# Two column sets side by side behind each norm, with the weights' low parts moved into it

### What does this kernel compute?

```python
def _layer_norm(x, g, b):
    mu = mean(x); var = mean(square(x - mu))
    return (x - mu) * rsqrt(var + LN_EPS) * g + b

def _mixer(h, ...):
    proj = h @ w_in                       # 2048 -> 4312 columns ("in"; dq in a later projection)
    u, fq, fk, fv, ff, dq, ckv, iq, ik, iw = split(proj)
    y_ssm = _s5_mixer(u, lam_re, lam_im, log_dt, b_re, b_im, c_re, c_im, d_skip, glu_w, glu_b)
    y_fox = _fox_attention(fq, fk, fv, ff, f_bias)
    y_dsa = _dsa_attention(...)           # indexer-selected keys
    return concat(rms(y_ssm), rms(y_fox), rms(y_dsa)) @ w_out

def _conv_ffn(h, w_up, conv_w, conv_b, w_down):
    val, gate = split(causal_depthwise_conv(h @ w_up) + conv_b)   # 2048 -> 11264 ("up")
    return (silu(gate) * val) @ w_down

def reference(x, ...):
    h = _layer_norm(concat(meta_tokens, x), ln_in_g, ln_in_b)     # 272 tokens
    for l in range(2):
        h = _layer_norm(ALPHA * h + _mixer(h, ...), ln1_g[l], ln1_b[l])
        h = _layer_norm(ALPHA * h + _conv_ffn(h, ...), ln2_g[l], ln2_b[l])
    return h[:, 16:, :]
```

### What does the change do?

The first eight blocks of the in and of the up projection become two sets of 256 columns: for k 0 to 7 both sets take each k in turn, then set 0 goes through k 8 to 15, then set 1. The host lays out these blocks in that order. The casts of blocks 4 to 7 stand on ScalarE inside the norm, behind chunks 3, 4, 6 and 7, and their low parts on VectorE likewise. The norm shifts two k tiles at a time instead of four. Five blocks instead of four stand ahead of the steps, the preparation has one low part in it instead of four, and its operations on c_st move into step 0. The up projection's first two convolutions leave their loops.

```diff
+FIRST_BLOCKS = [0, 4, 1, 5, 2, 3, 6, 7]
+AHEAD = 5
 IN_ORDER = [(t, b) for b in range(2) for t in range(WIDE)] + [(t, b) for t in range(WIDE, TILES_IN) for b in range(2)]
 STEPS = 2 * UT + 1
 
 
 def blocks_at(step, pos):
 
-    n = 4 + 7 * (step // 2) + 4 * (step % 2) + pos
+    n = AHEAD + 7 * (step // 2) + 4 * (step % 2) + pos
     return [n] if n < BLOCKS_IN and not (step % 2 and pos == 3) else []
...
+
+            def first_blocks(l, phase, places, lows, t0=0):
+
+                sets = [(n, FIRST_BLOCKS[n] // KB, (first_block(l, phase) + n) % SLOTS) for n in places]
+                b = FIRST_BLOCKS[places[0]] % KB
+                for kk in range(KB):
+                    k = b * KB + kk
+                    if k % 2 == 0:
+                        pe.wait_ge(xlo_made, CHUNKS * (2 * l + (phase == "up")) + k // 2 + 1)
+                    for n, p, slot in sets:
+                        if kk == 0:
+                            pe.wait_ge(lows, first_low(l, phase) + n + 1)
+                        lo_w = w_low(phase, slot).rearrange("p a b -> p (a b)").rearrange("p (k m) -> p k m", k=KB)
+                        for j in range(2):
+                            acc = ps[:, 2 * p + j, t0:NT]
+                            cols = slice(j * P, j * P + P)
+                            pe.matmul(acc, lo_w[:, kk, cols], x_hi[:, k, t0:NT], start=k == 0, stop=False)
+                            pe.matmul(acc, w_hi[:, slot, kk, cols], x_lo[:, k, t0:NT], start=False, stop=False)
+                            mm = pe.matmul(acc, w_hi[:, slot, kk, cols], x_hi[:, k, t0:NT], start=False, stop=k == DT - 1)
+                        if kk == KB - 1:
+                            mm.then_inc(block_used, 1)
 
...
+                    if n < WOVEN:
+                        if n == 0:
+                            pe.wait_ge(psum_free, first_group(l, "glu") + 2)
+                        if n in (0, 2):
+                            first_blocks(l, "in", (n, n + 1), in_lo_made)
+                        elif n >= 4:
+                            first_blocks(l, "in", (n,), in_lo_made)
+                        continue
...
+                    acc = ps[:, t % 2, t0:NT]
...
                         k = 2 * KB * b + kk
-                        if t < WIDE and k % 2 == 0:
...
-                in_blocks(l, range(4))
+                in_blocks(l, range(AHEAD))
...
-                products(l, "up", x_parts, lambda k: (xlo_made, CHUNKS * ln + k // 2 + 1), LAST_T0[0] if l == DEPTH - 1 else 0)
+                pe.wait_ge(psum_free, first_group(l, "up") + 2)
+                for places in ((0, 1), (2, 3), (4,), (5,), (6,), (7,)):
+                    first_blocks(l, "up", places, lo_made, query_t0(l))
+                products(l, "up", x_parts, None, query_t0(l))
...
+                    if following and c in (3, 4, 6, 7):
+                        cast(*following, SLOTS + (3, 4, 6, 7).index(c))
 
...
-                    act.wait_ge(block_used, first_block(l, "in") + n + 1)
+                    act.wait_ge(block_used, first_block(l, "in") + (n + 1 if n >= WOVEN else 6 if n < 6 else 8))
...
+                    woven = 2 if isinstance(i, int) and i + g == 0 else 0
+                    act.wait_ge(block_used, i * 4 + (first_block(l, "up") + 4 * (g + 1) + woven))
                     for j in range(2):
...
-                with act.Fori(0, FT - 2, 2) as i:
+                convolve(0, 0)
+                for n in range(8, 12):
+                    cast(l, "up", n)
+                convolve(1, 1)
+                with act.Fori(2, FT - 2, 2) as i:
...
+                def unshift(c, chunks=1):
+
+                    part = h[:, 2 * c:2 * (c + chunks), :]
+                    return mark(dve.tensor_tensor(part, part, spread(shift, 2 * chunks), ALU.add))
+
+                def scale(c, shifted):
+
+                    after(shifted)
+                    h2 = h[:, 2 * c:2 * c + 2, :]
+                    dve.tensor_tensor(h2, h2, spread(rstd[:, :], 2), ALU.mult).then_inc(scaled, 1)
+
+                def low_x(c):
+
+                    dve.wait_ge(xhi_made, CHUNKS * n + c + 1)
+                    t = slice(2 * c, 2 * c + 2)
+                    dve.tensor_tensor(x_lo[:, t, :], h[:, t, :], x_hi[:, t, :].bitcast(F32), ALU.subtract).then_inc(xlo_made, 1)
...
-                unshifted = [unshift(0)]
+                shifted = unshift(0)
                 dve.wait_ge(dev_made, n + 1)
                 mark(dve.reciprocal(rstd[:, :], rstd[:, :]))
                 after()
...
+                scale(0, shifted)
+                if n == 2 * DEPTH:
+                    for c in range(1, CHUNKS, 2):
+                        chunks = min(2, CHUNKS - c)
+                        shifted = unshift(c, chunks)
+                        for k in range(c, c + chunks):
+                            scale(k, shifted)
+                    return
+                scale(1, unshift(1))
+                low_x(0)
+                if n:
+                    low_part(*low_parts, 1)
+                scale(2, unshift(2))
+                low_x(1)
+                scale(3, unshift(3))
+                low_x(2)
+                low_part(*low_parts, 2)
+                low_part(*low_parts, 3)
+                scale(4, unshift(4))
+                low_x(3)
+                low_part(*low_parts, 4)
+                scale(5, unshift(5))
+                low_x(4)
+                scale(6, unshift(6))
+                low_x(5)
+                low_part(*low_parts, 5)
+                scale(7, unshift(7))
+                low_x(6)
+                low_x(7)
+                low_part(*low_parts, 6)
+                low_part(*low_parts, 7)
...
+                low_part(l, "in", 2 * SLOTS)
+                after()
+                def scale_outputs():
...
+                        if step == 0:
+                            scale_outputs()
...
+                convolve(0, 0)
+                for n in range(8, 12):
+                    low_part(l, "up", n)
+                convolve(1, 1)
+                with dve.Fori(2, FT - 2, 2) as i:
...
+def woven_first(blocks):
+
+    return np.concatenate([blocks[FIRST_BLOCKS], blocks[len(FIRST_BLOCKS):]], 0)
...
```

More of the change, by code:

```diff
@@ L90 @@
 WIDE = 4
+WOVEN = 2 * WIDE
+FIRST_BLOCKS = [0, 4, 1, 5, 2, 3, 6, 7]
+AHEAD = 5
 IN_ORDER = [(t, b) for b in range(2) for t in range(WIDE)] + [(t, b) for t in range(WIDE, TILES_IN) for b in range(2)]
@@ L95, in blocks_at @@
 def blocks_at(step, pos):
-    n = 4 + 7 * (step // 2) + 4 * (step % 2) + pos
+    n = AHEAD + 7 * (step // 2) + 4 * (step % 2) + pos
     return [n] if n < BLOCKS_IN and not (step % 2 and pos == 3) else []
 def tiles_before(step):
-    n = 4 + 7 * (step // 2) + 4 * (step % 2)
+    n = AHEAD + 7 * (step // 2) + 4 * (step % 2)
     return sum(b for _, b in IN_ORDER[0:max(n, 0)])
@@ L424, in products @@
                 with ExitStack() as loop:
-                    it = loop.enter_context(pe.Fori(0, groups // body)) if groups > body else 0
+                    it = loop.enter_context(pe.Fori(1, groups // body)) if groups > body else 0
                     for g in range(body):
@@ L436, in products @@
                             else:
-                                split_block(phase, slot, b, banks, blocks * KB, rhs, ready if g == 0 else None, t0)
+                                split_block(phase, slot, b, banks, blocks * KB, rhs, ready if ready and g == 0 else None, t0)
                         if phase != "up" and g == 2:
@@ L569, in in_blocks @@
                 for n in blocks:
+                    if n < WOVEN:
[6 more added lines that the diff above has]
+                        continue
                     t, b = IN_ORDER[n]
                     slot = (first_block(l, "in") + n) % SLOTS
-                    if b == 0 and t < WIDE:
-                        pe.wait_ge(psum_free, first_group(l, "glu") + 2)
-                    elif b == 0:
+                    if b == 0:
                         pe.wait_ge(in_read, l * TILES_IN + (t - 1 if t >= WIDE + 2 else t - WIDE + 1))
@@ L578, in in_blocks @@
                     t0 = query_t0(l) if IQ0 <= t < IQ0 + 8 or FQ0 <= t < FQ0 + 4 else 0
-                    acc = ps[:, t if t < WIDE else t % 2, t0:NT]
+                    acc = ps[:, t % 2, t0:NT]
                     for kk in range(2 * KB):
                         k = 2 * KB * b + kk
-                        if t < WIDE and k % 2 == 0:
-                            pe.wait_ge(xlo_made, CHUNKS * 2 * l + k // 2 + 1)
                         pe.matmul(acc, lo_w[:, kk, :], x_hi[:, k, t0:NT], start=k == 0, stop=False)
@@ L857, in cast, with layer_norm @@
                 act.activation(w_hi[:, slot, :, :], raw[:, slot, :, :], ACT.Copy).then_inc(hi_made, 1)
-            def layer_norm(n, gain, shift):
+            def layer_norm(n, gain, shift, following=None):
                 if n == 0:
@@ L890, in group_square @@
```

(47 more changed lines are left out.)

### Where does the old version spend its time?

The page is one execution under the profiler, slowest core; times in us unless marked ns, Lnnn a source line. Parts: engine busy times, 40 slices in busy tenths (PEclk is TensorE's granted clock), DMA queues, the critical chain, the costliest instruction groups (busy, mean ns, idle before and its releaser), DMA issues.

```text
span 2627.8 us, 54397 instructions
## 1 busy us (share of the span) xinstructions
PE 2529.5 (96%) x21046; PEld 2415.9 (92%) x21046; DVE 1795.1 (68%) x2834; ACT 1367.9 (52%) x2129; POOL 12.2 (0%) x21
## 2 busy tenths in 40 slices
PE   7999999889999999999989999998899999999997
PEld 6999788889999999999979997888899999998886
DVE  8788586776666666545578885877766666665555
ACT  6444465465555555333354444654656665653433
POOL 0000000000000000000000000000000000000000
PEclk8999999999999999999989999999899999999998
DMA  5433133345545554555534332333455555555553
GB/s 190 146 118 123 68 115 103 129 150 170 177 166 184 168 182 169 179 174 176 174 136 150 124 122 73 113 105 129 152 184 182 177 188 178 176 192 190 187 185 114
DMA packets 109723, 401.76 MB, mean 153 GB/s; under 512 B 12176, under 2 KB 12176, under 8 KB 109584
## 3 DMA queue, kind: packets, MB, share of 16 engines
q1 hardware_dynamic: 108432, 395.15, 44.1%
q0 software_dynamic: 1152, 4.63, 0.4%
HBM read 397.50 MB, written 2.23 MB: 152 GB/s over the span
## 4 chain that ended last, share of the span: by engine, by line
PE 87%; DVE 9%; ACT 2%; issue 2%; ACTq 0%; DVEq 0%; POOL 0%; POOLq 0%
PE ps L456 19%; PE ps L457 18%; PE ps L458 18%; PE ps L472 6%; PE ps L584 4%; PE ps L586 4%; PE ps L585 4%; PE ps L474 3%; PE ps L739 2%; PE ps L549 1%; PE ps L726 1%; DVE h L1283 1%; DVE h L1300 1%; PE ps L707 1%; PE ps L558 1%
## 5 line engine op out<-in xcount | busy, mean ns | idle before, releaser
L857 ACT ACTIVATE w_hi<-raw 128x1024 fp32r<-128x1024 f32 x728 | 764.0, 1057 | 745.2 <-PE ps L458 514.9
L1201 DVE TENSOR_TENSOR w_lo<-raw,w_hi 128x1024 fp32r<-128x1024 f32 x528 | 638.5, 1224 | 507.3 <-ACT w_hi L857 507.2
L457 PE MATMUL ps<-x_lo,w_hi 128*128 128x272 f32 (+1 forms) x2944 | 842.2, 286 | 0.0
L458 PE MATMUL ps<-x_hi,w_hi 128*128 128x272 f32 (+1 forms) x2944 | 840.7, 286 | 0.0
L456 PE MATMUL ps<-x_hi,w_lo 128*128 128x272 f32 (+1 forms) x2816 | 807.4, 287 | 19.8 <-DVE x_lo L1305 19.4
L458 PEld LDWEIGHTS ps<-x_hi,w_hi 128*128 128x128 f32 x2944 | 556.8, 189 | 0.0
L457 PEld LDWEIGHTS ps<-x_lo,w_hi 128*128 128x128 f32 x2944 | 556.7, 189 | 0.0
L456 PEld LDWEIGHTS ps<-x_hi,w_lo 128*128 128x128 f32 x2816 | 532.2, 189 | 22.6 <-issue 16.8
L585 PE MATMUL ps<-x_lo,w_hi 128*128 128x272 f32 (+1 forms) x960 | 279.8, 291 | 0.0
L586 PE MATMUL ps<-x_hi,w_hi 128*128 128x272 f32 (+1 forms) x960 | 279.8, 291 | 0.0
L472 PE MATMUL ps<-g_both,w_hi 128*128 128x512 f32 x704 | 246.4, 394 | 0.0
(11 more groups left out here) (296 smaller groups left out, 3839.3 us busy)
## 6 DMA issues: line engine op xcount, KB each, us to landing
raw<-stream SPq DMA_DIRECT2D x744, 512.0 KB, 3.3
h<-x SPq DMA_DIRECT2D x4, 544.0 KB, 5.5
out<-h SPq DMA_DIRECT2D x4, 544.0 KB, 2.7
cst<-consts POOLq DMA_DIRECT2D x2, 724.0 KB, 4.9
wkv<-w_kv POOLq DMA_DIRECT2D x2, 512.0 KB, 6.0
b_st<-ssm_b POOLq DMA_DIRECT2D x2, 512.0 KB, 7.3
c_st<-ssm_c POOLq DMA_DIRECT2D x2, 512.0 KB, 8.5
par<-params SPq DMA_DIRECT2D x1, 562.0 KB, 11.2
```

Source lines behind the costliest of these rows:

```text
L457: pe.matmul(acc, w_hi[:, slot, kk, cols], lo, start=False, stop=False)
L458: mm = pe.matmul(acc, w_hi[:, slot, kk, cols], hi, start=False, stop=k == tiles - 1)
L857: act.activation(w_hi[:, slot, :, :], raw[:, slot, :, :], ACT.Copy).then_inc(hi_made, 1)
L1201: dve.tensor_tensor(w_low(phase, slot), raw[:, slot, :, :], w_hi[:, slot, :, :].bitcast(F32), ALU.subtract).then_inc(in_lo_made if phase = ...
```

### How fast was the old version?

| what | value |
| --- | --- |
| time, median of 3 | 2629.27 us (2628.19 to 2629.3) |
| the profiled execution: own time, span | 2629.54 us, 2627.8 us |
| TensorE busy | 2529.5 us, 96% |
| VectorE busy | 1795.1 us, 68% |
| ScalarE busy | 1367.9 us, 52% |
| mean granted TensorE clock | 0.981 |
| one low part on VectorE | 1224 ns, 528 of them in this group |
| TensorE waiting for x_lo | 21.9 us (in projections), 19.4 us (up projections) |

### Did it help?

The edit hardly moved the run time (-0.22%).

The kernel takes 2623.27 us (median of 15, 2620.15 to 2626.03) against 2629.27 us (median of 15): 6.0 us less, a ratio of 0.9978 with a 95% interval of 0.9971 to 0.9985. The profiled execution took 2620.15 us (span 2618.4 us, mean clock 0.984); it is the shortest of its 15, so the 9.4 us between the two profiled spans holds some 3 us that the medians don't have.

A forecast was written before the change was run, and what follows sets the result against it. TensorE was taken to bound the stretches behind the norms, starting starved and at a low clock. Gains of 8 us in the ups and 1 us in the in projections made about 9 us less: 2621 us, range 2612 to 2629.

The forecast's parts named there:

- Up gains 8 us: Up projections behind the norms: each should gain about 4 us, 8 us together, of the time TensorE loses starved and at low clock.
- Two sets taken k by k keep TensorE busy from the first x_lo on: Behind the norms: each two-k chunk gives 24 matmuls, 2.9 us at full clock, against 2.4 us between x_lo chunks.
- 6 us at half clock, a loss of 3 us: Start of each up projection: TensorE runs 6 us at half clock, which loses 3 us.
- 1.5 us for later low parts: Each up projection: waits for later low parts take back about 1.5 us.
- x_lo comes 0.5 us sooner by the shorter first shift: In the norm: the shorter first unshift brings x_lo about 0.5 us forward.
- The in projection keeps little, since abp is the next gate: In projection: TensorE already waits for abp, which comes about when it did; gain 0.5 us per layer, 1 us in all.
- The way to the other side: Casts inside the norm wait for block_used, delaying ScalarE and VectorE; 7 us lost per in projection, 2635 us; slower: chance 0.10.

### Why the prediction held, and which of its steps failed

The time fell by 6.0 us to 2623.3 us; about 9 us by the sum and 2621 us as the figure were forecast, with the two up projections giving 8 and the two in projections 1. The main cause of the gain is the order of the up projection's first eight blocks together with the low parts inside the norm ahead of it: when TensorE's last wait in the norm ends, 60 of the first 192 matmuls are left to run instead of 132. In layer 0 the 72 matmuls between are worth 9.1 us at 0.126 us each; the last wait ends 4.9 us later, and of the 4.2 us that remain the stretch shows 4.14. The forecast had the filling right, but not what sets its end.

**Up gains 8 us: right in size.** The stretches from the variance of the norm ahead of up to the variance of the one behind down fell from 813.41 to 809.27 us and from 773.26 to 769.55 us, 7.85 us together. With the change made in up alone the kernel took 2621.0 us, the full gain and perhaps more. The loss that the forecast counted is there too: the 192 matmuls take 24.2 us at full rate, and from the first product of layer 0's up to block 8, the first block behind them, 31.2 us passed before and 27.6 us after, so some 7 us were lost before and 3.4 us after, where 8 and 4.5 were set down.

**Two sets taken k by k keep TensorE busy from the first x_lo on, and this is the gain: right that a second set has to fill the norm, wrong in how that counts.** The kernel with the change in up alone, but with these blocks in the old order, set by set, took 2635.2 us, slower than before the change: TensorE waited for chunk after chunk, and 108 matmuls were left at the last. So the second set's products are needed inside the norm. But it does not matter that they run k by k, nor how early: with the first four blocks taken one after the other the kernel took 2623.9 us, and its up stretches were 809.26 and 769.55 us, the same as with two sets k by k. The forecast gave every chunk 24 matmuls; only the first four chunks have them (k 0 to 7), the last four have 12, and there TensorE catches up with the norm. It waits for the last chunk, 26.08 us after the variance in both kernels, with 60 matmuls left, and a faster start is given back at that wait. Before, the first set went through all 16 k, so set 1 stood untouched, and block 8 began 38.15 us after the variance; with half of set 1 done ahead of set 0's second half it begins after 33.91 us. Low parts inside the norm have a price that the forecast put elsewhere: the last chunk itself comes later, its x_lo done 26.0 us after the variance instead of 23.1 us. Without them there it is worse: with the low parts of blocks 4 to 7 behind the norm the kernel took 2631.5 us, since 96 matmuls were then left behind the first of them.

**6 us at half clock, a loss of 3 us, and 1.5 us for later low parts: wrong as terms of the sum.** In layer 0's up projection with the change, with the first four blocks in turn, and with the change in up alone, the first matmul at full speed came 3.1, 3.4 and 5.6 us after the first product, and block 8 began 33.91, 33.89 and 33.89 us after the variance. What the clock cost in one trace, the wait for the last chunks took in another: with the change TensorE waited 1.4 us for the last two, with the clock's latest return only 0.2 us. And no wait for a low part appeared ahead of block 8. That the two terms came out near the 3.4 us lost is partly luck, as the last chunk sets the end.

**x_lo comes 0.5 us sooner by the shorter first shift: right.** The first product of layer 0's up came 6.29 us after the variance instead of 6.91 us, and with this shift alone in the kernel before, the up stretches fell by 0.54 and 0.55 us.

**The in projection keeps little, since abp is the next gate: right, but 1 us was too much.** In layer 1 the transposes of abp began 42.60 us after the variance in both kernels:

```profile
1380.15 1.09 PE L526 MATMUL ps<-cst,abp 128*128 128x128 f32 x8 [1.44 <-DVE abp L1418]
```

```profile
1374.55 1.33 PE L550 MATMUL ps<-cst,abp 128*128 128x128 f32 x8
```

After the change TensorE was one block further there, but had waited 3.0 us for that block's low part, a wait that the forecast did not name. Then, with the deferred operations on c_st on VectorE, the state space part's chunk kernel waited 2.2 us more for VectorE (this wait is gone with them put back), and the first chunk's outputs began 63.9 us after the variance instead of 61.4 us; the last chunk's, where a block is missing, began after 261.3 us instead of 261.2 us. In sum the stretch from the variance to the glu gates went from 266.50 to 266.65 us; in layer 0 it went from 268.76 to 266.65 us. The sum of both, 533.3 us, is hardly below the 533.8 to 537.6 us of five profiles that have this projection as it was (one of them with the shorter shift). Without the change in the in projection the kernel was 2 us faster by the medians, so its term is rather a cost than the gain of 1 us that was forecast; the intervals of the two ratios (0.9961 to 0.9982 against 0.9971 to 0.9985) overlap and don't settle it, and what would cost these 2 us stays open. The move of c_st into step 0 is needed there: with it taken back the kernel took 2627.3 us, TensorE waiting up to 5.9 us for abp.

**The way to the other side, that casts in the norm hold up ScalarE for block_used and cost 7 us per in projection: did not happen.** ScalarE's work on chunk 4 did start later, behind a cast that idled 0.7 us in layer 0's up and 2.1 us in layer 1's in projection, and VectorE's preparation for layer 1 began 28.4 us after the variance instead of 22.8 us, but with fewer low parts in it abp came where it had been.

### What carries over to other kernels?

Where a producer delivers its input in chunks and a faster consumer catches up with it, find the consumer's last wait and count the work left behind it. An order that has more of the work done by then gains what it moves across that point, less what it delays the last chunk (here 9.1 us less 4.9); doing the same work earlier within that time gained nothing here. All that this work needs besides the chunks, here the weights' low parts, has to be there by then too. And before a gain in front of a stage is counted, look which other input that stage waits for: behind abp the same reordering gave no gain that shows.

### What did the runs show of the hardware beyond this?

The peeled first convolutions changed more than their place. In the kernel before, ScalarE loads a function table ahead of casts and ahead of the gate function in the up projection's loop; groups of ScalarE before, busy us and mean ns:

```profile
L857 ACT ACT_TABLE_LOAD x42 | 53.9, 1283 | 0.7
L1149 ACT ACT_TABLE_LOAD x42 | 53.9, 1283 | 0.8
```

After the change only two loads are left in up:

```profile
L1185 ACT ACT_TABLE_LOAD x2 | 2.6, 1283 | 0.0
```

With one turn ahead of the loop, 82 of 84 loads are gone, and ScalarE's busy time fell from 1367.9 to 1266.7 us. That the peeling did this is likely, but no run has it alone. It moved no end: from block 8 of layer 0's up projection to the next variance it is 775.26 us with the loads and 775.36 us without, as TensorE is at its full rate of 66 matmuls in 8 us in that loop. The Trainium skill, "ScalarE: Activation LUTs", section "What ACT_TABLE_LOAD costs", gives about 1283 ns for one load, which is the mean here.

The clock fell behind one short pause: with the low parts of blocks 4 to 7 behind the norm, a wait of 4.1 us in the middle of the up projection was followed by 0.6 us at full rate and then by a stretch at 0.50, 10 matmuls in 2 us instead of 17. Block 8 came 1.7 us later than the matmuls left behind the wait would end at full rate, where the other traces show 0.2 to 0.4 us. The Trainium skill, "TensorE: Matmul & The Clock Gate", section "What's actually happening", says that the throttled clock is the default and activity releases it; this trace agrees, with 0.50 from 553 to 555 us, behind the pause, and 1.00 from 555 to 557 us, after TensorE had run on.
